# Two transformer blocks on one core: a residual loaded in parts, two norms' roots moved, PSUM banks swapped, block sums on VectorE

### What is the reference?

```
h = rms_norm(x, pre_mix_g) * (1 + sc1) + sh1
y = token_mixer(h)              # mLSTM in chunks beside attention with a window of 128, then @ w_out
x = x + g1 * rms_norm(y, post_mix_g)
h = rms_norm(x, pre_ffn_g) * (1 + sc2) + sh2
y = conv_ffn(h)                 # (h @ w_up), a causal conv of 3 taps, gelu(g) * val, @ w_down
x = x + g2 * rms_norm(y, post_ffn_g)
```

### What does the change do?

- The chunks' outputs move from `up[0]` to `up[1]`, their state updates from `up[1]` to `up[0]`. TensorE then waits only for the last head's copy (`c_last`) before the first scores; the turning of the values and the last two `turn_back`s come behind these scores. VectorE takes `maxima` of unit 0 ahead of `scale(7)`, from the sinks in SBUF, and `reciprocals` of unit 0 ahead of the values' low part. ScalarE's wait for `c_done` goes; GpSimd's moves behind the first scaling, with the first two casts of mixing operands.
- In `OutFirst` the root of half 1 goes behind the operands of `k` = 7.
- In `ConvFeedForward.act` the root goes ahead of the squares of `k` = 1 to 3.
- The 16 block sums of the first feed-forward go to VectorE (the second feed-forward keeps them on GpSimd).
- `OutSecond` loads the residual in parts of 0.5, 0.5, 1 and 2 MB, the last behind the loads of weight tiles 4 and 5; the adds wait part by part.

```diff
-        ps_main = [up[0][:, i * HALF:i * HALF + THREE]...
-        ps_update = up[1][:, 0:THREE]...
-        ps_last, ps_last_update = up[1][:, HALF:HALF + VA], up[1][:, HALF + VA:HALF + 2 * VA]
+        ps_main = [up[1][:, i * HALF:i * HALF + THREE]...
+        ps_update = up[0][:, 0:THREE]...
+        ps_last, ps_last_update = up[0][:, HALF:HALF + VA], up[0][:, HALF + VA:HALF + 2 * VA]
...
-            pe.wait_ge(kv_in[1], 16)
-            keys.pe(pe)
-            turn_back(NB - 2)
-            return lambda: turn_back(NB - 1)
+            def values_and_turn():
+                pe.wait_ge(kv_in[1], 16)
+                keys.pe(pe)
+                turn_back(NB - 2)
+                turn_back(NB - 1)
+                pe.wait_ge(c_scaled, NB)
+            return values_and_turn
...
+            first_maxima()
             scale(NB - 1)
             gated(NB - 2)
             gated(NB - 1)
...
-                            mix.pool_high(pool, 0)
...
                             if mixing(n, 0):
+                                if e == 0:
+                                    lead.pool_heads(pool)
+                                    mix.pool_high(pool, 0)
                                 mix.pool_high(pool, 1 + e)
...
-                        lead.dve(dve)
-                        if not full:
+                        if full:
+                            lead.dve(dve)
+                            maxima(At(0), 0)
+                        else:
+                            lead.dve(dve, lambda: maxima(At(0), 0, (sinks, sinks_in)))
                             nc.vector.tensor_copy(sink_neg, sinks)
                             nc.vector.tensor_copy(sink_pos, sinks_in).then_inc(S["sinks"], 1)
                             dve.wait_ge(S["sinks"], 1)
-                        maxima(At(0), 0)
+                            reciprocals(At(0), 0)
                         lead.dve_second(dve)
...
                 self.keys.act_values(act)
-                act.wait_ge(c_done, NB)
...
+            def pool_heads(self, pool):
                 pool.wait_ge(c_done, NB)
...
                 self.last_turn = chunk_pe(pe, self.keys)
-                pe.wait_ge(c_scaled, NB)
+                pe.wait_ge(c_last, NB)
...
-                norm.act_operands(act, 0, range(4, 7))
+                norm.act_operands(act, 0, range(4, DK))
                 norm.act_rstd(act, 0, 1)
-                norm.act_operands(act, 0, range(7, DK))
...
+            def dve_operands(self, dve, k):
+                F, n = self.F, 4 * k
+                dve.wait_ge(self.norm.op_lo, DK + k + 5)
+                b11, b12, b21, b22 = kept[:, k, half(0)], kept[:, k, half(1)], kept[:, k + 4, half(0)], kept[:, k + 4, half(1)]
+                nc.vector.tensor_tensor(b11, b12, b11, ALU.subtract).then_inc(F["tsum"], 1)
+                dve.wait_ge(F["tsum"], n + 1)
+                nc.vector.tensor_tensor(b12, b12, b22, ALU.subtract).then_inc(F["tsum"], 1)
+                dve.wait_ge(F["tsum"], n + 2)
+                nc.vector.tensor_tensor(b22, b22, b11, ALU.subtract).then_inc(F["tsum"], 1)
+                dve.wait_ge(F["tsum"], n + 3)
+                nc.vector.tensor_tensor(b21, b21, b22, ALU.subtract).then_inc(F["tsum"], 1)
...
                 for k in range(4):
                     self.added(act, 6, k)
                     tail.square(act, 0, k, 1, self.y[:, k, :])
-                tail.act_rstd(act, 1, 0)
+                    if k == 0:
+                        tail.act_rstd(act, 1, 0)
...
                 self.lead.dve(dve)
+                self.dve_operands(dve, 0)
+                self.dve_operands(dve, 1)
                 for i, k in self.T_SPLITS[0:3]:
                     self.dve_sum(dve, i, k)
                 for t in range(2):
                     self.dve_taps(dve, 0, t)
                 self.dve_weight(dve, 2, 0)
                 self.dve_weight(dve, 2, 3)
+                self.dve_operands(dve, 2)
                 self.dve_first(dve, 0)
                 self.dve_weight(dve, 2, 6)
                 for i, k in self.T_SPLITS[3:6]:
                     self.dve_sum(dve, i, k)
+                self.dve_operands(dve, 3)
...
                 self.pool_weights(pool, 2)
-                for k in range(4):
-                    self.pool_operands(pool, k)
                 self.pool_weights(pool, 3)
...
+            BACK = (slice(0, 1), slice(1, 2), slice(2, 4), slice(4, DK))
+            def reload(self, sp):
+                sp.wait_ge(self.lead.op_lo, self.lead.lows)
+                for part, loaded_ in zip(self.BACK[:3], self.back):
+                    sp.dma_start(xt[:, part, :], x_park[:, part, :]).then_inc(loaded_, 16)
+            def sp(self, sp):
+                self.reload(sp)
+                for t in range(4, DK + 4):
+                    load(sp, At(self.base + t), tile_source(At(self.base + t)))
+                    if t == 5:
+                        sp.dma_start(xt[:, self.BACK[3], :], x_park[:, self.BACK[3], :]).then_inc(self.back[3], 16)
...
-                    if t == 0:
-                        dve.wait_ge(self.back, 16)
+                    if t < 3:
+                        dve.wait_ge(self.back[t], 16)
                     add(t, 0).then_inc(up_free, 1)
+                dve.wait_ge(self.back[3], 16)
```

More of the change, by code:

```diff
@@ L1310, in block_kernel @@
         THREE = 3 * VA
-        ps_main = [up[0][:, i * HALF:i * HALF + THREE].rearrange("p (h b) -> p h b", b=VA) for i in range(2)]
-        ps_update = up[1][:, 0:THREE].rearrange("p (h b) -> p h b", b=VA)
-        ps_last, ps_last_update = up[1][:, HALF:HALF + VA], up[1][:, HALF + VA:HALF + 2 * VA]
+        ps_main = [up[1][:, i * HALF:i * HALF + THREE].rearrange("p (h b) -> p h b", b=VA) for i in range(2)]
+        ps_update = up[0][:, 0:THREE].rearrange("p (h b) -> p h b", b=VA)
+        ps_last, ps_last_update = up[0][:, HALF:HALF + VA], up[0][:, HALF + VA:HALF + 2 * VA]
         ps_k, ps_v = heads(down[0][:, 0:512]), heads(down[0][:, 512:1024])
@@ L1504, in chunk_pe, with chunk_dve @@
                     update(c + 1)
-            pe.wait_ge(kv_in[1], 16)
-            keys.pe(pe)
-            turn_back(NB - 2)
-            return lambda: turn_back(NB - 1)
-        def chunk_dve(dve, keys):
+            def values_and_turn():
[5 more added lines that the diff above has]
+            return values_and_turn
+        def chunk_dve(dve, keys, first_maxima):
             def weigh(c):
@@ L2019, in _, with maxima @@
                 def _(dve):
-                    def maxima(n, e):
+                    def maxima(n, e, sinks_=None):
                         n, e = norm(n, e)
@@ L2033, in maxima @@
                             dve.wait_ge(S["stat"], u.val(add=1))
-                            nc.vector.scalar_tensor_tensor(out=ng, in0=mx, scalar=-SC, in1=sink_neg[:, 4 * e:4 * e + 4],
+                            neg, pos = sinks_ or (sink_neg, sink_pos)
+                            nc.vector.scalar_tensor_tensor(out=ng, in0=mx, scalar=-SC, in1=neg[:, 4 * e:4 * e + 4],
                                                            op0=ALU.mult, op1=ALU.min).then_inc(S["neg_max"], 1)
                             dve.wait_ge(S["neg_max"], u.val(add=1))
-                            nc.vector.tensor_tensor(sk, ng, sink_pos[:, 4 * e:4 * e + 4], ALU.add)\
+                            nc.vector.tensor_tensor(sk, ng, pos[:, 4 * e:4 * e + 4], ALU.add)\
                               .then_inc(S["sink_arg"], 1)
@@ L2081, in ahead @@
                             maxima(At(0), 1)
-                            reciprocals(At(0), 0)
                     def body(n, more):
@@ L2137, in pe, with dve @@
                 self.last_turn = chunk_pe(pe, self.keys)
-                pe.wait_ge(c_scaled, NB)
+                pe.wait_ge(c_last, NB)
             def pe_second(self, pe):
                 self.last_turn()
-            def dve(self, dve):
+            def dve(self, dve, first_maxima):
                 in_dve(dve)
-                chunk_dve(dve, self.keys)
+                chunk_dve(dve, self.keys, first_maxima)
                 dve.wait_ge(c_done, NB)
@@ L4091, in block_kernel @@
         retired_later = retire("norm_ffn_") + retire("mix_") + retire("ffn1_")
-        x_again = sem("x_again")
+        x_again = [sem(f"x_again{i}") for i in range(4)]
         norm2_2 = SecondNorm("norm2_2", xt, lambda k: par_col("norm2_g_2", k), None, 4, keep=kept)
```

4 lines of the change are left out of this document (3 added, 1 removed).

### Where does the old version spend its time?

The page is one execution under the profiler, slowest core; times in us unless marked ns, Lnnn a source line. Parts: engine busy times, 40 slices in busy tenths (PEclk is TensorE's granted clock), DMA queues, the critical chain, the costliest instruction groups (busy, mean ns, idle before and its releaser), DMA issues.

```text
span 2278.7 us, 28954 instructions
## 1 busy us (share of the span) xinstructions
PE 2191.4 (96%) x10080; PEld 1778.8 (78%) x10080; DVE 1615.0 (71%) x2191; ACT 1122.2 (49%) x1916; POOL 793.3 (35%) x578
## 2 busy tenths in 40 slices
PE   6999998998899999999998999999999999999999
PEld 5888886686688888888876767777778888888887
DVE  6658357727999999985797579993675555556686
ACT  5652257736554444455455578872343333334533
POOL 1120044424623232342022536661364343433310
PEclk9999999999999999999999999999999999999999
DMA  9356532033133232299854230003423333338986
GB/s 353 99 182 221 179 93 65 28 111 130 55 103 120 89 119 90 93 317 387 311 166 141 68 102 20 28 0 130 130 70 102 107 102 107 102 120 318 368 280 230
DMA packets 282782, 332.35 MB, mean 146 GB/s; under 512 B 18626, under 2 KB 180754, under 8 KB 282138
## 3 DMA queue, kind: packets, MB, share of 16 engines
q1 hardware_dynamic: 279976, 323.10, 41.9%
q0 software_dynamic: 2208, 7.37, 0.9%
q10 hardware_dynamic: 465, 0.17, 0.0%
HBM read 251.90 MB, written 79.73 MB: 146 GB/s over the span
## 4 chain that ended last, share of the span: by engine, by line
PE 54%; DVE 9%; POOL 6%; DMA 4%; issue 3%; ACT 3%; SPq 1%; POOLq 0%; DVEq 0%; ACTq 0%
PE ps L2698 11%; PE ps L2699 11%; PE ps L2700 11%; POOL cbuf L1786 4%; DMA shared<-ffn_blocks 3%; PE ps L2724 3%; PE ps L2725 3%; PE ps L2726 3%; PE ps L358 1%; PE ps L360 1%; PE ps L359 1%; DVE wlo L2904 1%; PE ps L326 1%; DVE sum_lo L2907 1%; PE ps L327 1%
## 5 line engine op out<-in xcount | busy, mean ns | idle before, releaser
L2698 PE MATMUL ps<-sum_hi,whi 128*128 128x512 f32 x640 | 249.7, 390 | 1.8 <-DVE cbuf L3419 0.9
L2700 PE MATMUL ps<-sum_hi,wlo 128*128 128x512 f32 x640 | 249.0, 389 | 0.0
L2699 PE MATMUL ps<-sum_lo,whi 128*128 128x512 f32 x640 | 249.0, 389 | 0.0
L2724 PE MATMUL ps<-sum_lo,whi 128*128 128x512 f32 x616 | 240.7, 391 | 0.8 <-ACT arena L2809 0.8
L2726 PE MATMUL ps<-sum_lo,wlo 128*128 128x512 f32 x616 | 239.7, 389 | 0.0
L2725 PE MATMUL ps<-sum_lo,whi 128*128 128x512 f32 x616 | 239.7, 389 | 0.0
L2698 PE MATMUL ps<-hhi,whi 128*128 128x512 f32 x480 | 188.1, 392 | 7.8 <-DVE cbuf L3374 3.3
L2700 PE MATMUL ps<-hhi,wlo 128*128 128x512 f32 x480 | 187.7, 391 | 0.0
L2699 PE MATMUL ps<-hlo,whi 128*128 128x512 f32 x480 | 187.7, 391 | 0.0
L1786 POOL TENSOR_TENSOR cbuf<-cbuf,attn_stats 128x1024 f32<-128x1024 f32 x80 | 151.7, 1896 | 88.2 <-DVE attn_stats L2048 88.2
L796 POOL TENSOR_TENSOR cbuf<-cbuf 128x512 f32<-128x512 f32 (+1 forms) x50 | 77.3, 1548 | 300.8 <-ACT cbuf L783 298.3
(11 more groups left out here) (455 smaller groups left out, 5573.9 us busy)
## 6 DMA issues: line engine op xcount, KB each, us to landing
shared<-ffn_blocks SPq DMA_DIRECT2D x154, 256.0 KB, 5.0
lead_work<-in_w_down SPq DMA_DIRECT2D x105, 256.0 KB, 4.4
arena<-in_w_down SPq DMA_DIRECT2D x100, 256.0 KB, 3.8
raw<-in_w_up SPq DMA_DIRECT2D x36, 512.0 KB, 4.8
ffn_blocks<-chunk_work SPq DMA_DIRECT2D x66, 256.0 KB, 2.3
ffn_blocks<-lead_work SPq DMA_DIRECT2D x66, 256.0 KB, 2.3
raw<-in_w_in SPq DMA_DIRECT2D x32, 512.0 KB, 4.7
arena<-in_w_ada SPq DMA_DIRECT2D x32, 512.0 KB, 5.7
```

What stands on the lines that cost most here:

```text
L2698: nc.tensor.matmul(o, hi[:, ws], mhi, start=fresh and k == 0, stop=False, skip_group_check=True)
L2699: nc.tensor.matmul(o, hi[:, ws], mlo, start=False, stop=False, skip_group_check=True)
L2700: mm = nc.tensor.matmul(o, lo[:, ws], mhi, start=False, stop=(k == 3), skip_group_check=True)
L2724: nc.tensor.matmul(o, hi[:, ws], mhi, start=fresh, stop=False, skip_group_check=True)
```

### How fast was the old version?

| | |
|---|---|
| median of 3 runs | 2281.62 us (2280.39 to 2284.87) |
| the profiled execution's own time | 2280.47 us |
| its span | 2278.7 us |
| TensorE matmul busy | 2191.4 us, 96% |
| VectorE / ScalarE / GpSimd busy | 1615.0 / 1122.2 / 793.3 us |
| mean granted TensorE clock | 0.99 |

### Did it help?

The kernel now needs 0.52% less time.

The changed kernel took 2270.64 us (median of 6 runs, 2267.28 to 2274.82), the kernel before 2282.52 us beside it (6 runs, 2280.33 to 2285.38). The ratio is 0.9948, 95% interval 0.9933 to 0.9962: 11.9 us faster. The same kernel measured again (e5) gave 0.9947, 0.9931 to 0.9962. The forecast was 2269.3, so it was met within 1.4 us, and the sum of 12.3 us within 0.4. Of its five terms three (B, D, E) were right, one (A) was right on average and not in the way I worked it out, and one (C) brought almost nothing.

The account below looks back on a forecast made before the run. TensorE's matmuls fill 2191.4 of 2278.7 us, so gains come only from standstills and half clock. 2.6 + 0.4 + 0.6 + 1.2 + 7.5 = 12.3 off 2280.47 gives 2268.2, or 2269.3 on the median's scale; range 2264.5 to 2275.5.

Parts of the forecast that it names:

- B: First output projection: with the root behind k = 7, VectorE starts its next chain 0.4 us earlier.
- D: First feed-forward: 16 block sums moved from GpSimd to VectorE end the taps 1.2 us earlier.
- E: Second output projection: residual in four parts saves 5.0 us of wait and 2.5 us of half clock, 7.5 in all.
- A: Start of the first attention: earlier scores and maxima start unit 2's exponentials 2.6 us earlier.
- C: End of the first feed-forward: root ahead of three squares lets the awaited low part start earlier, a gain of 0.6 us.
- Rival 4: The clock drops elsewhere, from A's idler TensorE or E's or D's fall staying: 2.5 us a stretch, 2271.8; chance 12%.
- What is late next is VectorE: Start of the first attention: after the 2.6 us gain, VectorE and no longer TensorE is late.
- I take 0.6 between a free start (1.0) and none (0): End of the first feed-forward: low part, meeting GpSimd's third add, gains between 1.0 us and nothing; 0.6 taken.
- Rival 3: End of the first feed-forward: locks hold the low part behind GpSimd's third add; C brings 0.1, total 2269.8; chance 10%.
- rival 2: First feed-forward: block sums are slow on VectorE, 1.72 us each, and the kernel gets slower, 2298; chance 4%.

Follow-up runs that it names:

- e5: The changed kernel itself measured once more, nothing altered; 2272.13 us, ratio 0.9947 to the kernel before.
- e7: Changed kernel with banks still swapped, but the first maxima on VectorE put back behind the last gating; 2275.21 us, ratio 0.9963.
- e4: Changed kernel with the root back behind all four squares at the end of the first feed-forward; 2272.27 us, ratio 0.9952.
- e9: Changed kernel with GpSimd's six second-half adds of squares at the first feed-forward's end cut to 8 columns from 512; 2267.39 us, ratio 0.9940.
- e10: Changed kernel with GpSimd's adds cut to 8 columns and the root back behind all four squares; 2267.27 us, ratio 0.9928.
- e3: Changed kernel with the 16 block sums of the first feed-forward back on GpSimd; 2272.65 us, ratio 0.9949.
- e1: Changed kernel with the residual of the second output projection in one transfer again; 2278.76 us, ratio 0.9979.
- e11: Changed kernel with the residual in two parts, tile 0 (0.5 MB) and tiles 1 to 7 (3.5 MB); 2271.58 us, ratio 0.9950.
- e12: Changed kernel with the residual in two parts, tiles 0 to 5 (3 MB) and 6 to 7 (1 MB); 2274.46 us, ratio 0.9955.

### Why the prediction came out right, and where it did not

E and D, the larger part of the sum, came about by the steps that were worked out. That the total fits to 0.4 us is in part luck: in the first pair of profiles A brought 0.9 more than its term and C 0.5 less, and A moves by up to 3.5 us with where the clock falls.

**A, 2.6 forecast, 2.5 to 3.1 shown.** The steps are those of the trace, with one instruction pair overpriced by 0.3 us. What I had not allowed for is that the clock is part of the price on both sides: I counted before's half clock (3.4 us from 354.4 on) in with its rows and gave the new start a full one. Rival 4 (one fall, 2.5 us) is real in kind, since 9 of 10 profiled executions of the new start have at least one, but before has it as well, and the falls cost 0.2 to 2.8 us. That 2.6 lies near the mean is luck. "What is late next is VectorE" was right, and e7 adds that it stood right behind TensorE before: the early maxima on VectorE are some 2.5 us of the gain, and the swapped banks are what lets them run so early.

**B, 0.4 forecast, 0.3 to 0.4 shown by the traces** (31.95 us between the two halves' operands before, 31.54 to 31.62 in all thirteen with B). No kernel undid B alone.

**C, 0.6 forecast, 0.1 shown at best** (e4; -0.6 where the clock fell a second time). The step that failed: "I take 0.6 between a free start (1.0) and none (0)". The free start came, 1.0 us at the low part. But I followed it to the first wait and not to the end of VectorE's queue. VectorE starts 2.05 us earlier (6.42 to 4.37) and ends its 16 instructions 0.08 earlier (21.66 to 21.58): 1.15 us went into stretches, since GpSimd's third add now lies on `L849` of k = 2 (1.64 us instead of 0.75), and the rest into a wait for ScalarE, busy with the squares behind the root. Rival 3 foresaw the lock and its size, 0.1, though not the place: it had the low part held, and the low part was early. The row is 1.64 beside a full add, and 0.75 in e9, where the short third add is over by then. The Trainium skill (SBUF — State Buffer, Who interferes with whom) has a lock between VectorE with both inputs in SBUF and GpSimd reading SBUF; this pair agrees with it.

With short adds VectorE ended 0.36 us earlier with the early root (e9) than with the late one (e10), and TensorE only 0.05. The early one's execution had TensorE at half clock for 6.8 us behind the wait and e10's for 3.4, which may have eaten the rest; one execution each doesn't show it.

**D, 1.2 forecast, 0.9 to 1.1 shown** (e3). The price of 0.69 us a sum was read off a neighbour's row; rival 2, the slower one, would have needed 0.7 with nothing given back, and the stretched instructions did give their time back.

**E, 7.5 forecast, 6.8 to 7.35 shown** (e1). 5.0 of wait and 2.3 of half clock, in the proportion that the rows of before had. e11 shows that the first part lands as early with 3.5 MB behind it as with 1.5, e12 that a stall half as long costs 3.9, clock included.

**What stays open:** why an execution's span reaches L1475 anywhere between 347.2 and 351.4 us, whatever the kernel. It spreads the times by several us, and that before and after differed there by only 0.1 us was luck of this pair.

### What carries over to other kernels?

When an instruction on one engine is moved forward, follow it to the end of the queue of the engine that paces the stretch, not to the first wait that becomes shorter: the first wait here fell by 1.0 us and the queue ended 0.08 us earlier. Where one engine's instructions are stretched by another's, moving work onto the stretched engine can shorten its time (16 sums more, 7 us less busy). And of a large transfer that is waited for, only the part that the first consumer needs has to be early; ask for it first, and count the clock behind the stall as part of its price.

### What did the runs show of the hardware?

- At the second output projection a stall of TensorE of 2.40 us came with 3.4 us of half clock, one of 4.72 or 5.02 us with 6.8 us, partly inside the stall; in matmul time that cost 1.5 and 2.1 to 2.3 us.
- The length of a stall alone does not say whether the clock falls: at L1475 TensorE waits 2.3 to 2.7 us in all fourteen profiled executions, and the clock fell within 1.3 us behind it in eight of them (waits of 2.27 to 2.70 us) and not in six (2.45 to 2.70 us).
- The same program has its half-clock stretches in different places from one execution to the next, and a stretch of 6.8 us cost 0.2 us where TensorE waited for VectorE anyway (84.7 against 84.5), while one of 3.4 us about 1 us behind L1475 cost 1.1.
- A two-input VectorE instruction of 0.7 to 0.75 us took 1.6 to 1.8 beside a GpSimd add of 512 columns, and 0.75 beside one of 8 columns; GpSimd's add takes 1.3 us alone, 1.6 us a piece in the changed kernel's threes beside VectorE (4.77 and 4.66 for three) and 1.9 in the first three of before (5.57). In the changed kernel VectorE pays the larger share.
- 0.5 MB at the head of a queue landed after 3.7 to 3.9 us whether 1.5 or 3.5 MB stood behind it.
